# Page gathers and first chunk loads begun during the last projection block, gate transposes inside block 2

## The edit

Three things move. (1) SyncE loads keys, values and triangles of the first chunks as soon as each part of the activations that they overwrite was read for the last time: after groups 0 and 1 of block 28, and after group 2. The stores of outputs now follow these loads. (2) GpSimd gathers six of the eight key pages once block 28's low part is made, the other two after the last block and ahead of clearing the Y tiles. (3) The transposes of the gates stand between the high and the low products of block 2's group 0, and the square sums of group 2 ahead of the last low product of block 1.

```diff
+            for i in range(2):
+                sp.wait_ge(nat_out[i], 16 * H)
+            sp.wait_ge(group_done, through(NBLK - 1) - 3 - 2)
+            load_keys(0)
+            for c in range(2, 6):
+                load_triangles(c)
+            sp.wait_ge(group_done, through(NBLK - 1) - 3 - 1)
+            load_values(0)
+            load_keys(1)
+            load_values(1)
+            for c in range(2, 4):
+                load_keys(c)
+            blocks_made(sp, NBLK - 1)
+            for c in range(2, 4):
+                load_values(c)
+            sp.dma_start(SS[:, :, :], ssm_in).then_inc(state_in, 16)
             sp.wait_ge(kv_copied, 2 * H)
             sp.dma_start(kT_o, kO[:, :, :]).then_inc(out_done, 16)
...
-            blocks_made(sp, NBLK - 1)
-            for i in range(2):
-                sp.wait_ge(nat_out[i], 16 * H)
...
-            for c in range(2):
-                load_chunk(c)
-            for c in range(2, 4):
-                load_triangles(c)
-            for c in range(2, 4):
-                load_chunk(c)
-            for c in range(4, 6):
-                load_triangles(c)
-            sp.dma_start(SS[:, :, :], ssm_in).then_inc(state_in, 16)
...
-            def gather(dst, src, s):
+            def gather(dst, src, s, first=0, end=NPG):
 
-                for j in range(NPG):
+                for j in range(first, end):
                     pool.indirect_dma_start(out=dst[:, j, :], out_offset=None, in_=src,
                                             in_offset=bass.IndirectOffsetOnAxis(ap=idx[:, j:j + 1], axis=0)).then_inc(s, 16)
...
+            pool.wait_ge(w_lo_done, splits(NBLK - 1) - 1)
+            gather(pages, cache_k, kpage_in, 0, 6)
             blocks_made(pool, NBLK - 1)
+            gather(pages, cache_k, kpage_in, 6, NPG)
             for t in (*Y5, *Y6):
                 pool.memset(t[:, :, :], 0.0).then_inc(y_zero, 1)
...
-            gather(pages, cache_k, kpage_in)
             scaled_keys(0)
             scaled_keys(1)
...
                     sums_x(1)
                     first_low(0, g)
                     first_high(1, g)
+                    sums_x(2)
                 first_low(1, g)
-            sums_x(2)
-            aux("gates", 0)
             for n in range(2, NBLK):
...
                         pe.matmul(out, hi[:, k, :], act_lo[:, g, k], start=False, stop=False)
                     if g == 0:
+                        if n == 2:
+                            aux("gates", 0)
                         pe.wait_ge(w_lo_done, splits(n) - 1)
```

More of the change, by code:

```diff
@@ L502, in _, with load_keys, load_values, load_chunk @@
                         sp.dma_start(triangles(c), lt_d[c].rearrange("h j i -> j h i")).then_inc(lt_first, 16)
+            def load_keys(c):
+                sp.dma_start(kn_g[:, c % 4], kn_d[c].rearrange("h p d -> p h d")).then_inc(g_in[c % 4], 16)
+            def load_values(c):
+                sp.dma_start(bv_g[:, c % 4], bv_d[c].rearrange("h p d -> p h d")).then_inc(g_in[c % 4], 16)
+            def load_chunk(c):
+                if c >= 4:
+                    sp.wait_ge(s_made, c - 3)
+                load_keys(c)
+                load_values(c)
+            def load_triangles(c):
+                if c >= 6:
+                    sp.wait_ge(x6_ready, c - 3)
+                sp.dma_start(triangles(c), lt_d[c].rearrange("h j i -> j h i")).then_inc(tri_g[c % 4], 16)
+            assert 3 * 4 * KT * G3 == 32832 and 10240 <= 4 * KT * G3 and 20480 <= 2 * 4 * KT * G3
+            for i in range(2):
[9 more added lines that the diff above has]
+            for c in range(2, 4):
+                load_keys(c)
+            blocks_made(sp, NBLK - 1)
+            for c in range(2, 4):
+                load_values(c)
+            sp.dma_start(SS[:, :, :], ssm_in).then_inc(state_in, 16)
             sp.wait_ge(kv_copied, 2 * H)
```

## The program it belongs to

```python
def mixer_inputs(x, ln1, w_in, b_f, a_log, dt_bias):
    h = rmsnorm(x, ln1)
    qa, ka, va, fa, qkv_b, z, bb, aa = split_cols(h @ w_in)
    lf = jax.nn.log_sigmoid(fa + b_f)
    beta = jax.nn.sigmoid(bb)
    g = -jnp.exp(a_log) * jax.nn.softplus(aa + dt_bias)
...
# gdn_chunked: the delta rule in chunks
    sol = lax.linalg.triangular_solve(a, rhs, left_side=True, lower=True, unit_diagonal=True)
    def step(S, xs):
        v_new = u_n - jnp.einsum('bhcd,bhde->bhce', w_n, S)
        o = jnp.einsum('bhcd,bhde->bhce', qg_n, S) + jnp.einsum('bhcs,bhse->bhce', qk_n, v_new)
        S = S * gl_n[..., None, None] + jnp.einsum('bhcd,bhce->bhde', kg_n, v_new)
...
# sample_layer: paged keys and values of the sample
    k_all = jnp.concatenate([ck[page_table].reshape(DB, P, H_A, HD_A), k], axis=1)
    v_all = jnp.concatenate([cv[page_table].reshape(DB, P, H_A, HD_A), v], axis=1)
    fo = fox_attend(q, k_all, v_all, d_all[:, P:], d_all, q_pos, k_pos)
...
# layer_output
    h = x + mix @ w_o
    u = jax.nn.relu(rmsnorm(h, ln2) @ w_up)
    return h + (u * u) @ w_down
```

## Baseline

| | |
|---|---|
| time, median of 3 runs | 558.03 us (552.84 to 569.38) |
| profiled execution | 551.2 us, its slowest core's span 549.5 us |
| spans of the cores | 549.5, 549.1, 544.5, 548.9, 546.2, 538.3, 545.3, 539.6 us |
| TensorE (PE) busy | 513.3 us, 93% |
| VectorE, ScalarE, GpSimd busy | 225.8, 144.6, 119.2 us |
| granted clock by core | 0.955, 0.967, 0.971, 0.967, 0.965, 0.981, 0.962, 0.974 |

### Profiler output for the unedited kernel

The page is one execution under the profiler, slowest core; times in us unless marked ns, Lnnn a source line. Parts: engine busy times, 40 slices in busy tenths (PEclk is TensorE's granted clock), DMA queues, the critical chain, the costliest instruction groups (busy, mean ns, idle before and its releaser), DMA issues.

```text
span 549.5 us, 8698 instructions; the slowest of 8 cores (538.3 to 549.5 us)
## 1 busy us (share of the span) xinstructions
PE 513.3 (93%) x3688; PEld 484.3 (88%) x3688; DVE 225.8 (41%) x484; ACT 144.6 (26%) x215; POOL 119.2 (22%) x104
## 2 busy tenths in 40 slices
PE   0998999999999999999999979997989999999996
PEld 0778999999899888979797969996989999999996
DVE  0867778664696347555501302273323100000003
ACT  2945466633233422102120221121202100000001
POOL 4011131110001851301110467135850000000000
PEclk9997999999989999999999975697999999999999
DMA  8513103334497550110530296136999999994001
GB/s 242 186 42 114 38 2 78 76 78 112 101 276 207 150 129 27 39 38 1 127 65 1 66 281 213 38 97 200 277 303 336 322 329 338 330 333 166 1 1 39
DMA packets 57192, 79.65 MB, mean 145 GB/s; under 512 B 15922, under 2 KB 41666, under 8 KB 56770
## 3 DMA queue, kind: packets, MB, share of 16 engines
q1 hardware_dynamic: 48802, 71.48, 43.6%
q0 software_dynamic: 1536, 4.21, 2.7%
q10 hardware_dynamic: 6816, 3.41, 2.1%
HBM read 70.13 MB, written 8.97 MB: 144 GB/s over the span
## 4 chain that ended last, share of the span: by engine, by line
PE 88%; DVE 3%; another core or an unknown queue 3%; ACT 2%; DMA 2%; issue 2%; SPq 0%; DVEq 0%; ACTq 0%
PE PS L1723 10%; PE PS L1728 10%; PE PS L1560 10%; PE PS L1561 10%; PE PS L1565 10%; PE PS L1552 4%; PE PS L1513 3%; PE PS L1660 3%; PE PS L1621 2%; PE PS L1645 2%; DMA x_all<-xT 2%; PE PS L1421 2%; PE PS L1419 2%; PE PS L1432 2%
## 5 line engine op out<-in xcount | busy, mean ns | idle before, releaser
L1560 PE MATMUL PS<-act_hi,hi_a 128*128 128x342 f32 x360 | 118.7, 334 | 1.0 <-issue 1.0
L1561 PE MATMUL PS<-act_lo,hi_a 128*128 128x342 f32 x360 | 114.8, 323 | 0.3 <-issue 0.3
L1560 PEld LDWEIGHTS PS<-act_hi,hi_a 128*128 128x128 f32 x360 | 69.1, 192 | 2.7 <-issue 2.6
L1561 PEld LDWEIGHTS PS<-act_lo,hi_a 128*128 128x128 f32 x360 | 69.2, 192 | 1.0 <-issue 1.0
L426 POOL TENSOR_TENSOR lo_a<-raw_a,hi_a 128x1024 fp32r<-128x1024 f32 x15 | 36.1, 2404 | 156.0 <-ACT hi_a L751 156.0
L1565 PE MATMUL PS<-act_hi,lo_a 128*128 128x342 f32 x360 | 64.5, 321 | 0.0
L1723 PE MATMUL PS<-a_t,raw_c 128*128 128x130 f32 x512 | 59.1, 275 | 0.0
L1728 PE MATMUL PS<-u_t,raw_c 128*128 128x130 f32 x512 | 58.8, 275 | 0.0
L1565 PEld LDWEIGHTS PS<-act_hi,lo_a 128*128 128x128 f32 x360 | 58.7, 190 | 0.0
L1723 PEld LDWEIGHTS PS<-a_t,raw_c 128*128 128x128 f32 x512 | 58.2, 190 | 0.0
L1728 PEld LDWEIGHTS PS<-u_t,raw_c 128*128 128x128 f32 x512 | 58.0, 191 | 0.0
(11 more groups left out here) (290 smaller groups left out, 790.1 us busy)
## 6 DMA issues: line engine op xcount, KB each, us to landing
raw_c<-wup SPq DMA_DIRECT2D x32, 512.0 KB, 17.3
raw_c<-wdn SPq DMA_DIRECT2D x32, 512.0 KB, 17.8
raw_a<-win SPq DMA_DIRECT2D x23, 512.0 KB
x_all<-xT SPq DMA_DIRECT2D x3, 1368.0 KB, 14.3
wo_t<-wo SPq DMA_DIRECT2D x8, 512.0 KB, 10.7
spare_a<-win SPq DMA_DIRECT2D x6, 512.0 KB, 6.1
kn_d<-nat SPq DMA_DIRECT2D x4, 512.0 KB, 5.2
kn_g<-kn_d SPq DMA_DIRECT2D x8, 256.0 KB, 4.6
```

What stands on the lines that cost most here:

```text
L1560: pe.matmul(out, hi[:, k, :], act_hi[:, g, k], start=(k == 0), stop=False)
L1561: pe.matmul(out, hi[:, k, :], act_lo[:, g, k], start=False, stop=False)
```

## Expected

After the projections TensorE's program order, waits and clock were taken to bound the kernel. Core 0: 549.5 - 8 - 12 + 1 - 3 = 527.5 us; from the 558 us median about 22 less 2 came off: 537 us, range 528 to 548.

## Timing with the edit

The edit saved 3.5% of the run time.

The changed kernel takes 536.28 us (median of 4 runs, 534.74 to 537.24), the kernel before took 562.54 us in the same series (552.84 to 569.38). The ratio is 0.9653 with a 95% interval of 0.9566 to 0.9739: 3.5% faster. A ratio compares only the fast executions of each kernel, and some of the kernel before were slow, so it is not the quotient of the two medians. The profiled execution took 537.24 us; its cores span 525.2, 526.4, 526.6, 522.9 us (die 0) and 531.7, 532.8, 535.5, 532.5 us (die 1).

The account below looks back on a forecast made before the run.

Parts of the forecast that it names:

- The main path: Head of chunk loop: moving transfers to about 284 to 305 us removes TensorE's waits and shrinks the half-clock stretch.
- That both waits would go: First chunks: 3.9 us for ScalarE's corrections on core 0 and 6.8 us for chunk 2's triangle tile on core 5 vanish.
- The rival outcome: Early gathers stall the last two blocks' evictions, half clock only moves: about 557 us; chance 0.15 for within 2%.
- Why the corrections were late: First two chunks, core 0: ScalarE's corrections start late while gathers and chunk loads fill the DMA engines; TensorE waits 3.9 us.
- The clock: Core 0, 324 to 354 us: 16 + 14 us at half clock after the waits shrink by about 12 us.
- The term of 12 us for core 0: Half-clock saving after the waits, allowing for waits that take the place of slow matmuls.
- 8 us for the waits: Core 0, first chunks: 3.9 us wait for corrections plus some 4 us of gaps around it go.
- The term that was missed: Core 5 was forecast at some 523 us; value gathers stay, with the idle time at 366 to 382 us.
- 2 us were held back for waits elsewhere: Whole kernel: 2 us taken off the gain of about 22 us for waits that now end last elsewhere.
- The gates' transposes: Inside block 2: 16 matmuls cover a TensorE wait of 2.9 us, on top of the other savings.
- The later clearing of the Y tiles: GpSimd clears the Y tiles some 2.5 us later; counted among the little that is added.

Follow-up runs that it names:

- The first four experiments: Kernel before with only loads moved, only key gathers moved, only gates' transposes moved, or filler matmuls added: 562.43, 560.39, 552.58 and 559.07 us.
- the last two: Changed kernel with key gathers, or value gathers, replaced by one plain 2 MB load: 536.21 and 527.40 us.

## Review

### Why the prediction was right, and where a step of it was not

The forecast of 537 us (528 to 548) met the measured 536.28 us. The main path was as argued, one cause was named wrongly, and 8 to 10 us on the die that sets the time were missed. They hardly show in the total, and that is luck.

**The main cause.** The kernel is 3.5% faster because the change takes away two different waits of TensorE at the head of the chunk loop, and with them the slow clock behind them. From the start of this loop to the first MLP product the cores of die 0 took 114.5 us and those of die 1 110.9 us, and now take 97.6 and 101.5 us, 13 us less in the mean; the projection before it ends 2.8 us sooner. On one die the wait was for ScalarE's corrections of the triangular inverses, which are late beside GpSimd's page gathers; on the other it was for a triangle tile whose load came late. Each of the two moves alone shows no gain in the time of the slowest core: with the loads moved alone the kernel took 562.4 us and with the key gathers moved alone 560.4 us, against 555.1 us before (three of the six executions of the latter took 546 to 552 us, so a gain of about 1% isn't excluded there). With the loads alone one die ran in 527 to 534 us and the other in 547 to 561 us, because ScalarE's corrections were still late there (9.8 us of idle time on one core, where an undisturbed core has 3.9). With the gathers alone TensorE waited up to 6.1 us for the state tile, last of the late loads, and on core 0 the clock fell to 0.77 from 324 to 340 us.

**That both waits would go** held: 3.9 us for ScalarE's corrections on core 0 and 6.8 us for the triangle tile on core 5 are both gone. The rival outcome, that early gathers stall the evictions of the last two projection blocks, did not come: TensorE is busy for 30.9 to 32.0 of the 32 us from 280 to 312 us.

**Why the corrections were late** was the wrong step. The prediction said that they start late while gathers and chunk loads fill the DMA engines. Traffic is not the cause: with the same 2 MB of keys loaded plainly by SyncE at the old place, no correction was late at a DMA share of 0.92 to 1.05 and the kernel took 536.2 us, and with the chunk loads moved away and the gathers left, they were late by as much as before (9.8 us of idle time against 9.7). What shows is that waits of ScalarE and VectorE that fall beside GpSimd's indirect gathers end late, on the cores of one die. The Trainium skill, "SBUF — State Buffer", section "SBUF: two separate sides", says that among the engines only the port pair shared by GpSimd and VectorE makes one wait for another, and that ScalarE never waits for anyone there. No run here shows a port; by that rule this pair is not what reached ScalarE, whose idle time beside the gathers was 9.8 us. Whether the making of descriptors or the gathers' completion signals delay the waits, and why one die alone, stays open.

**The clock** behaved as said: 1.00 from 324 to 354 us on core 0, where 0.50 and 0.51 stood. The term of 12 us for core 0 (with 8 us for the waits) was about right: core 0 was forecast at 527.5 us and spans 525.2 us. Part of that is luck, for die 0 is not the disturbed one in this execution, and the 3.5 us that core 0 stood idle at 366 to 382 us before, for VectorE's late waits, are not its own any more. Filler matmuls put into the waits priced the slow clock apart from the wait: one stretch took 11.3 us at 2.4 GHz, and 16.3 to 21.6 us after a wait of 6 to 7 us, in part or whole at 1.2 GHz. The Trainium skill, "TensorE: Matmul & The Clock Gate", section "What's actually happening", has the same two levels and ties the lower one to idle time and the higher one to activity. The traces agree as far as the fall after these waits goes, but not on the way back: before the change core 0 stayed at 0.50 and 0.51 for 30 us of which TensorE was busy for 29.7.

**The term that was missed** is what GpSimd's other indirect gathers cost the disturbed die. Core 5 was forecast at 523 us, as if it would stay free of them, and it spans 532.8 us. About half of the 10 us lies in the chunk loop, at the value gathers: TensorE waits 3.3 us for VectorE, the clock is 0.78 from 354 to 366 us, and the loop takes 100.6 us where the terms of the forecast give 95.9. The other half was lost before the loop, which starts at 309.2 us where they give 304.7: by eight gathers of the sample's cached decays, TensorE stood idle for 2.8 us near 181 us and its clock was 0.78 from 184 to 190 us, and such idle time was again on that die alone. That die sets the time. With the value gathers replaced by a plain load (which reads the cache's first pages and not those of the page table), 5.4 us of late VectorE wait disappear, the loop falls to 94.0 us on die 1 and to 92.8 us on die 0, and the kernel takes 527.4 us (ratio 0.951). No run took the gathers of the decays away.

The 537 us came out in spite of this for two reasons that have nothing to do with the mechanism. The sum started at the timed median of 558.0 us, 6.8 us above the profiled execution from which its terms were read, and 2 us were held back for waits elsewhere. (The terms as written give 558 - 22 + 2 = 538 us.)

**The gates' transposes** were sized well: 2.9 us of wait forecast to go, and with that part alone the loop starts 3.4 us earlier in the mean (306.0 against 309.4 us). **The later clearing of the Y tiles** costs nothing: VectorE waits 3.4 us for it in place of 1.0 on core 0, but TensorE reaches the next product without waiting.

### What to carry to other kernels

Take the slowest core apart by die or by core before you price a change: two groups of cores can lose the same time for different reasons, and curing one of them can leave the slowest core where it was. Count a wait of TensorE together with the stretch at half clock behind it, which cost 5 to 10 us here after waits of 6 to 7 us. Keep indirect gathers on GpSimd away from stretches in which ScalarE or VectorE stand in TensorE's chain, and load plainly what needs no index: the Trainium skill, "DMA: Bandwidth & Descriptors", section "Issuing engine by pattern", gives plain loads to SyncE and indirect ones to GpSimd, and here a plain load in place of the value gathers took the kernel from 536.3 to 527.4 us. In this kernel the pages do need the index, so that load leaves out the page table and its 9 us show a price and not a remedy.

### What the runs showed of the hardware that was not expected

- In seven of eight profiled executions the four cores of exactly one die had waits of ScalarE or VectorE that no known event released, beside GpSimd's gathers; the other die never. It was die 0 in two of them and die 1 in five. The eighth, in which keys were gathered during the projection and values loaded plainly, had none.
- TensorE is reached too: in all eight profiled executions it stood idle for 0.7 to 5.4 us between 172 and 200 us, beside or just behind the last of eight indirect gathers of the decays, on all four cores of one die and on no core of the other. In the seven it is the die with the late waits.
- Which die it is looks like a matter of the chip. The first four experiments ran on one chip, and there it is die 1 in all four profiles, and the kernel before has its slowest core on die 1 in seven of seven executions; the last two ran on another chip, and there it is die 0, with the slowest core on die 0 in seven of seven.
- On the odd cores of the disturbed die a single wait mostly lasts until after the last gather, by 2.2 to 2.4 us in the kernel before (9.7 us of idle time on core 1); on the even cores it often comes in pieces, as 2.0, 2.4 and 1.1 us on core 6 of the changed kernel.
- The same gathers issued during projection block 27 and after block 28 delayed no wait of the chunk loop on any core (on core 0 they were issued from 279.7 to 287 us and from 305.0 to 307.4 us), though one die had its value waits delayed in the same execution.
- Core 6 of the changed kernel fell to 0.79 in the mean of 324 to 340 us without idle time: its TensorE was busy for all 16.00 us of that stretch and for 11.85 of the 12 us before. What set the clock back there stays open.
